# RWKV scan on one core: two PSUM banks in turn per direction, and the products of v of a step issued in the step before

**Profile.** How to read it: one execution, slowest core, us unless ns; L and a number is a source line. 1 busy time by engine, 2 the same in 40 slices (tenths; PEclk the granted TensorE clock), 3 DMA queues, 4 the chain that set the end, 5 groups by cost and what they waited for, 6 DMA issues and landing times. The chain is left out here.

```text
span 4529.1 us, 95628 instructions
## 1 busy us (share of the span) xinstructions
PE 4222.4 (93%) x44497; PEld 2559.6 (57%) x44497; DVE 1340.8 (30%) x2819; ACT 480.0 (11%) x920; POOL 224.3 (5%) x498
## 2 busy tenths in 40 slices
PE   5999999999999996999999979999968999999995
PEld 2677777777777775777777745544433333333331
DVE  1133352524335252144444451110131121111112
ACT  1011121212112121001011100000010000000001
POOL 0000101101010110100000000000000000000000
PEclk8999999999999998999999979999988999999997
DMA  9211211111111111312121037863159999999997
GB/s 356 66 50 45 60 51 38 48 48 53 46 54 53 42 48 31 98 49 58 49 59 49 23 125 266 274 225 112 60 202 342 375 399 390 390 391 401 387 390 275
DMA packets 414690, 733.67 MB, mean 162 GB/s; under 512 B 16270, under 2 KB 259284, under 8 KB 391380
## 3 DMA queue, kind: packets, MB, share of 16 engines
q1 hardware_dynamic: 405364, 686.12, 42.3%
q0 software_dynamic: 8928, 41.43, 3.2%
HBM read 686.59 MB, written 40.89 MB: 161 GB/s over the span
## 5 line engine op out<-in xcount | busy, mean ns | idle before, releaser
L540 PE MATMUL psR<-hT,slot 128*128 128x320 f32 x3584 | 1022.1, 439 | 7.4 <-PEq L348 6.2
L540 PEld LDWEIGHTS psR<-hT,slot 128*128 128x128 f32 x3584 | 666.7, 190 | 279.9 <-issue 17.3
L1071 PE MATMUL psH<-hT,slot 128*128 128x320 f32 x1536 | 424.5, 435 | 18.6 <-PEq L55 18.6
L1071 PEld LDWEIGHTS psH<-hT,slot 128*128 128x128 f32 x1536 | 289.6, 191 | 133.8 <-issue 21.1
L1071 PE MATMUL psH<-hT,whg 128*128 128x320 f32 x1024 | 282.7, 432 | 0.0
L1350 PE MATMUL psM<-branches,slot 128*128 128x512 f32 x512 | 264.4, 598 | 8.2 <-PEq L55 8.2
L1071 PEld LDWEIGHTS psH<-hT,whg 128*128 128x128 f32 x1024 | 192.5, 190 | 76.5
L1944 DVE SCALAR_TENSOR_TENSOR slot<-slot,psE 128x512 f32<-128x512 f32 (+1 forms) x32 | 16.3, 551 | 585.4 <-ACT slot L1904 585.4
L584 PEld LDWEIGHTS psR<-X 32*32 32x32 f32 x12160 | 131.8, 107 | 88.9 <-issue 88.2
L891 DVE TENSOR_TENSOR X<-X,psR 128x160 f32<-128x160 f32 x128 | 41.0, 321 | 450.8 <-ACT X L782 381.3
L584 PE MATMUL psR<-X 32*32 32x32 f32 (+1 forms) x12160 | 153.4, 200 | 21.5 <-issue 13.8
(11 more groups left out here) (372 smaller groups left out, 5045.6 us busy)
## 6 DMA issues: line engine op xcount, KB each, us to landing
slot<-in_w_in SPq DMA_DIRECT2D x83, 1024.0 KB, 5.9
hT<-in_ada_w SPq DMA_DIRECT2D x64, 1024.0 KB, 8.2
hT<-in_moe_w_gate SPq DMA_DIRECT2D x48, 1024.0 KB, 19.0
branches<-in_moe_w_up SPq DMA_DIRECT2D x48, 1024.0 KB, 18.9
mergedT<-in_moe_w_gate SPq DMA_DIRECT2D x45, 1024.0 KB, 20.3
mergedT<-in_moe_w_down SPq DMA_DIRECT2D x40, 1024.0 KB, 20.2
hT<-in_moe_w_down SPq DMA_DIRECT2D x40, 1024.0 KB, 20.5
branches<-in_moe_w_down SPq DMA_DIRECT2D x40, 1024.0 KB, 23.0
```

The source lines that it names most:

```text
L540: mm = nc.tensor.matmul(ps[:, 2 * (n % 2) + h, 0:HALF], w[n % SLOTS][:, k, :], S["hT"][:, k, h * HALF:(h + 1) * HALF], start=(k == 0), sto ...
L1071: mm = nc.tensor.matmul(ps[:, b + h, 0:HALF], w[i][:, k, :], S["hT"][:, k, h * HALF:(h + 1) * HALF], start=(k == 0), stop=(k == KT - 1))
```

**Starting point.**

| what | value |
|---|---|
| time, median of 3 | 4533.95 us (4530.65 to 4538.13) |
| profiled execution, first to last instruction | 4529.1 us |
| TensorE busy | 4222.4 us, 93% |
| VectorE busy | 1340.8 us, 30% |
| ScalarE busy | 480.0 us, 11% |
| mean granted TensorE clock | 0.970 |
| copies to nR by ScalarE | 160, first at 383.4 us, the last at 1782.0 us |

**Reference program.**

```python
def _rwkv7_scan(s0, r, w, k, v, kk, a):
    def step(s, inp):
        r_t, w_t, k_t, v_t, kk_t, a_t = inp
        sa = jnp.einsum('bhvk,bhk->bhv', s, -kk_t)
        s = (s * w_t[:, :, None, :] + sa[..., None] * (kk_t * a_t)[:, :, None, :]
             + v_t[..., None] * k_t[:, :, None, :])
        return s, jnp.einsum('bhvk,bhk->bhv', s, r_t)
```

**Change tried.** A step's sums R, state and Sa lie in one bank per direction, in three parts of 64 columns. Before, it was bank 4 + d in every step. Now even steps use bank 4 + d and odd steps one of the two banks of the projection's tile that has been copied out. The two products of v with which a step's R and state begin are issued one step ahead (`from_values(j + 1)`), into the other bank, behind the products with nR and ahead of those with cSA; the products for step 0 come before its state is there. In the last part of a step both state products now come before both y products of cSA.

```diff
+        scan_bank = lambda r, d, j: (4 if j % 2 == 0 else 2 * (1 - r % 2)) + d
+        scan_part = lambda r, d, j, i: ps[:, scan_bank(r, d, j), i * L:(i + 1) * L]
...
-                St = [ps[:, 4 + d, 0:L] for d in both]
-                Rs = [ps[:, 4 + d, L:2 * L] for d in both]
-                Sa = [ps[:, 4 + d, 2 * L:3 * L] for d in both]
+                W("tile_taken", min(first_gate(r) + 5, TILES))
                 Yv = lambda c: ps[:, 6, c * L:(c + 1) * L] if c < 8 else ps[:, 7, (c - 8) * L:(c - 7) * L]
-                for d in both:
-                    heads(St[d], s0[:, d, :], ci).then_inc(sem("s0_turned"), 1)
+
+                def from_values(j):
+                    for d in both:
+                        c = order[d][j]
+                        heads(scan_part(r, d, j, 1), Ak[d][:, c, :], Vn[:, c, :], stop=j == 8, part=True)
+                        mm = heads(scan_part(r, d, j, 0), BK[d][:, c, 1, :], Vn[:, c, :], start=False, stop=False, part=True)
+                        if j == 8:
+                            mm.then_inc(sem(f"r_sums{d}"), 1)
+                for d in both:
+                    heads(scan_part(r, d, 1, 0), s0[:, d, :], ci).then_inc(sem("s0_turned"), 1)
+                from_values(0)
                 for j in range(NCH):
                     q = j % 2
                     hs = j != 8
                     begun = j in (0, 8)
                     for d in both:
-                        c = order[d][j]
                         W(f"state_ready{d}", 11 * r + j + 1)
-                        heads(Rs[d], Ak[d][:, c, :], Vn[:, c, :], stop=not hs, part=True)
-                        mm = heads(St[d], BK[d][:, c, 1, :], Vn[:, c, :], start=False, stop=False, part=True)
                         if hs:
-                            mm = heads(Rs[d], KR[d][:, c, 0, :], Sc[d][:, q, :], start=False, part=True)
-                        mm.then_inc(sem(f"r_sums{d}"), 1)
+                            heads(scan_part(r, d, j, 1), KR[d][:, order[d][j], 0, :], Sc[d][:, q, :], start=False, part=True)\
+                                .then_inc(sem(f"r_sums{d}"), 1)
...
                     for d in both:
                         W(f"nr_ready{d}", 10 * r + j + 1)
-                        heads(Sa[d], X[d][:, order[d][j], 0, :], nR[d], start=False, part=True).then_inc(sem(f"sa_sums{d}"), 1)
+                        heads(scan_part(r, d, j, 2), X[d][:, order[d][j], 0, :], nR[d], start=False, part=True).then_inc(sem(f"sa_sums{d}"), 1)
+                    if j + 1 < NCH:
+                        from_values(j + 1)
+                    for d in both:
+                        W(f"sa_ready{d}", 10 * r + j + 1)
+                        heads(scan_part(r, d, j, 0), BK[d][:, order[d][j], 0, :], cSA[d], start=False, part=True).then_inc(sem(f"state_sums{d}"), 1)
                     for d in both:
                         c = order[d][j]
-                        W(f"sa_ready{d}", 10 * r + j + 1)
-                        heads(St[d], BK[d][:, c, 0, :], cSA[d], start=False, part=True).then_inc(sem(f"state_sums{d}"), 1)
                         heads(Yv(c), cSA[d], Rb[d][:, c, :], start=False, part=True).then_inc(sem("y_sums"), 1)
```

More of the change, by code:

```diff
@@ L677, in scan @@
                     W(f"state_ready{d}", 11 * r + 11)
-                    heads(St[d], Sc[d][:, 0, :], ci).then_inc(sem("final_turned"), 1)
+                    heads(ps[:, 4 + d, 0:L], Sc[d][:, 0, :], ci).then_inc(sem("final_turned"), 1)
             fill(3 * TILE)
@@ L791, in _ @@
                         W(f"r_sums{d}", 10 * r + j + 1)
-                        A(nR[d][:, :], ps[:, 4 + d, L:2 * L], ACT.Copy, scale=-1.0).then_inc(sem(f"nr_ready{d}"), 1)
+                        A(nR[d][:, :], scan_part(r, d, j, 1), ACT.Copy, scale=-1.0).then_inc(sem(f"nr_ready{d}"), 1)
                 W("y_sums", 20 * r + 20)
@@ L899, in _ @@
                     W("s0_turned", 2 * r + d + 1)
-                    did(V.tensor_copy(Sc[d][:, 0, :], ps[:, 4 + d, 0:L]), f"state_ready{d}", 11 * r + 1)
+                    did(V.tensor_copy(Sc[d][:, 0, :], scan_part(r, d, 1, 0)), f"state_ready{d}", 11 * r + 1)
                 for d in both:
@@ L907, in _ @@
                         W(f"sa_sums{d}", 10 * r + j + 1)
-                        V.tensor_copy(cSA[d][:, :], ps[:, 4 + d, 2 * L:3 * L]).then_inc(sem(f"sa_ready{d}"), 1)
+                        V.tensor_copy(cSA[d][:, :], scan_part(r, d, j, 2)).then_inc(sem(f"sa_ready{d}"), 1)
                     for d in both:
@@ L912, in _ @@
                         if j == 8:
-                            V.tensor_scalar(Sc[d][:, q, :], ps[:, 4 + d, 0:L], etot[d][:, c:c + 1], None, ALU.mult)\
+                            V.tensor_scalar(Sc[d][:, q, :], scan_part(r, d, j, 0), etot[d][:, c:c + 1], None, ALU.mult)\
                                 .then_inc(sem(f"state_ready{d}"), 1)
                         else:
-                            V.scalar_tensor_tensor(out=Sc[d][:, q, :], in0=ps[:, 4 + d, 0:L], scalar=etot[d][:, c:c + 1], in1=Ec[d][:, :],
+                            V.scalar_tensor_tensor(out=Sc[d][:, q, :], in0=scan_part(r, d, j, 0), scalar=etot[d][:, c:c + 1], in1=Ec[d][:, :],
                                                    op0=ALU.mult, op1=ALU.add).then_inc(sem(f"state_ready{d}"), 1)
```

**Effect.** Run time went down by 0.54%.

The changed kernel takes 4510.48 us (median; 4503.16 to 4513.22) against 4532.72 us for the kernel before in the same comparison. The ratio is 0.9946, 95% interval 0.9934 to 0.9958, so it is faster by 0.42% to 0.66%, 19 to 30 us. The profiled execution spans 4510.5 us.

What follows compares the result with a forecast made beforehand. The scan was taken as one chain of TensorE, ScalarE and VectorE in turns, so step savings reach the end: 0.39 less 0.02 is 0.37 us x 80 steps = 29.6, about 29 us, giving 4,505 us, range 4,492 to 4,520.

Steps and rivals of the forecast that it cites:

- The sum: Over the eight scans: 0.37 us x 80 steps = 29.6 us, about 29 us after step eight's smaller gain.
- A full step: One step of the scan, 2.62 us before: saves 0.39 us at its front, gives back about 0.02, net 0.37 us.
- step eight: The scan step that has no product with the state: gives less, so 29.6 us becomes about 29 us.
- The front: From the state to the product with nR in each step: falls from 1.22 to 0.83 us, saving 0.39 us.
- The gap: TensorE's 0.45 us between nR's products and cSA's: nearly holds the four products of v (0.47 us), about 0.02 given back.
- The rest of the step: From cSA's product to the next step: stays at 0.72 us, since the first direction's state sets it.
- The rival that was forecast: Denser products cost clock: at half clock a step's 16 products take 3.7 us, kernel about 4,620 us; slower 0.04.
- The whole kernel: Kernel time: 4,505 us, range 4,492 to 4,520; faster 0.89, same 0.07.

**Why the prediction was right.**

**The main cause.** The kernel became faster because in each step of the scan the four products of v, 0.47 us of TensorE's queue, left the stretch between the state and the product with nR, where they stood ahead of it in the queue, and went into a gap in which TensorE only waited for VectorE's copy to cSA. In the profiled executions the eight scans shrank from 212.5 us to 183.4 in sum. With only the order of the last products changed, or only the second bank added, they stayed at 212.5 and 212.3 us.

**The sum.** The forecast was 29 us; the scans gave 29.1. That they agree so closely is partly luck. A full step saved 0.40 us, not the forecast 0.37. Against that, step eight, which has no product with the state, saved only 0.22 us in the first scan (some 1.4 us less in sum, where the forecast took off 0.6), the first step of the first scan began 0.09 us later behind the product with the initial state, and the last scan, in part at the lower clock in both kernels, saved 3.15 us where the others saved about 3.71.

**The front,** the stretch of a step from the state to the product with nR, was forecast to fall from 1.22 us to 0.83, not by the full 0.47 us of the four products, because the second direction's state comes about 0.25 us after the first. Measured 0.83. Two kernels bear out that the second state sets it: with the products of cSA in the old order (state and y of the first direction, then of the second) the state updates ended 0.04 us later and the front was 0.87 us; with the products of v moved to the end of the step both states were there in time and the front was 0.70 us, the bare queue time of its six products.

**The gap,** in which TensorE waits for the copy to cSA, was forecast to take in the four products at a cost of 0.02 us. Measured 0.70 us from nR's product to cSA's, 0.68 before. With the same products issued at the end of the step in its place, a scan took 23.96 us against 22.61: the place is worth a third of the gain in the scans (10.0 of 29.1 us), issuing ahead at all, with the new order, the rest.

**The rest of the step,** from cSA's product to the next step, was forecast to stay at 0.72 us and measured 0.69: VectorE's first state update starts 0.35 us after cSA's product, 0.38 before. With the products of v at the end of the step, where TensorE stands idle ahead of cSA's product as it did before, it is 0.38 again; why is not shown. The step was 2.22 us against 2.25 in the forecast's terms (2.62 less 0.37).

**What did not matter by itself.** Taking two banks in turn, alone, gave a ratio of 1.0000 and a scan of 26.30 us; by the code it is there so that the next step's sums can begin while this step's are still added to and read. Issuing ahead inside one bank was not tried. The Trainium skill, PSUM — Partial Sum Buffer, "PSUM bank collisions raise a hardware error", says that the hardware does not arbitrate or stall when two engines meet in one bank, it raises an error; by that there is no hidden stall in one bank for a second to remove, and the unchanged 26.30 us agree. Issuing both state products of cSA ahead of the y products, alone, gave 1.0001: with the products of v still in the front, the second direction's product with the state stands behind them in the queue, 0.35 us after the first direction's, whether its state comes 0.04 us sooner or not.

**The rival that was forecast,** a lower clock from the denser stream, did not come: the granted clock in the first scan was 1.00 before and after, with TensorE busy 89% and 98% of the stretch between its first and last copies to nR.

**The whole kernel** was forecast at 4505 us and measured 4510.48, 22 us faster by the medians and 24.5 by the ratio (19 to 30). 29.1 us of 4532.7 would be a ratio of 0.9936, inside the interval. In the profiled executions the missing part lies outside the scans (7.2 us up to the last one), and nothing shows it to be a price of the change. The kernels with the order alone and with the second bank alone, whose scans are unchanged, took 1580.0 and 1580.7 us there, against the change's 1578.4 and the earlier kernel's 1571.1. The two other kernels that issue ahead gained as a whole about what their scans gained, by ratios whose intervals span some 15 us: 27 us against 26.4 with the products of cSA in the old order, 19 against 19.1 with the products of v at the end of the step.

**What to carry to other kernels.**

In a chain that hops between engines, look for products that do not depend on the hop just awaited, and find where their engine waits for another one; moving them there is worth their issue time at the front, less the time for which the next limit then holds the front up (here the other direction's state: 0.39 us were saved of 0.47). The place matters as well as the lead: the same products one step ahead, but behind the last product in place of the gap, gave two thirds of the gain in the scans. Price such a move from the starts of neighbouring products (0.117 us here), not from the length that the timeline shows for one product (0.28 us), since products overlap.

**What the runs showed that was not expected.**

TensorE sometimes stood idle in the stretch of small products ahead of a scan, with nothing in the profile that it waited for (the profile calls this "issue"). Timeline of TensorE in the kernel after, second pair (weight loads left out):

```profile
507.69 2.05 PE L542 MATMUL psR<-hT,slot 128*128 128x320 f32 x7
509.67 1.01 PE L586 MATMUL psR<-X 32*32 32x32 f32 x80
513.27 3.75 PE L542 MATMUL psR<-hT,slot 128*128 128x320 f32 x8 [2.58 <-issue]
516.94 1.05 PE L586 MATMUL psR<-X 32*32 32x32 f32 x80
517.92 2.42 PE L542 MATMUL psR<-hT,slot 128*128 128x320 f32 x8
```

After an idle 2.58 us the next eight products of the projection took 3.75 us, where the eight at 517.92 took 2.42, so the stall cost about 3.9 us (an estimate: 2.58 idle and 1.33 on the eight products). The granted clock was 0.60 over those 3.75 us and 1.00 over the 2.42. That pair's time ahead of its scan was 175.8 us against 172.4 before. The granted clock from 505 to 530 us was 0.93 here and 1.00 from 504 to 529 in the kernel before. Waits of this kind by the small products and the projection's summed to 15.0 us before, 18.0 after, and 18.2 to 20.7 in the four other kernels, one execution each; differences of this size are part of what a gain of half a per cent is measured against. What holds TensorE up there was not tried. In the kernel after, the DMA engines were 97% busy through the 2.58 us shown and 68% through the longest such wait (4.74 us, from 1710.59), but at most 6% through the others of over half a microsecond, so busy DMA engines are not what they have in common.
